# Layer 0's normalised input: rooting x in place, whole h on ScalarE, and products of ones on TensorE while x arrives

**Profile.** The page is one execution under the profiler, slowest core; times in us unless marked ns, Lnnn a source line. Parts: engine busy times, 40 slices in busy tenths (PEclk is TensorE's granted clock), DMA queues, the critical chain, the costliest instruction groups (busy, mean ns, idle before and its releaser), DMA issues.

```text
span 1189.5 us, 19794 instructions
## 1 busy us (share of the span) xinstructions
PE 1154.9 (97%) x7892; PEld 1090.9 (92%) x7892; DVE 610.7 (51%) x1387; ACT 448.8 (38%) x1015; POOL 364.0 (31%) x284
## 2 busy tenths in 40 slices
PE   3989999999999999999999999999999999999997
PEld 2789989989999999999999999998999999999997
DVE  4747766765664533252485354676344452324246
ACT  4433455444453111142354354544445311114233
POOL 1023331154352121223352233124434212222343
PEclk9999999999999999999999999999999999999999
DMA  8613132333310112224451111222211011222235
GB/s 344 221 55 113 67 106 71 106 103 101 119 59 19 36 53 89 91 92 160 139 193 53 62 47 38 79 98 68 65 57 52 28 44 36 89 93 80 101 115 179
DMA packets 41994, 110.56 MB, mean 93 GB/s; under 512 B 5936, under 2 KB 20400, under 8 KB 40624
## 3 DMA queue, kind: packets, MB, share of 16 engines
q1 hardware_dynamic: 37872, 105.38, 25.9%
q10 hardware_dynamic: 4032, 3.93, 0.9%
HBM read 99.08 MB, written 10.22 MB: 92 GB/s over the span
## 4 chain that ended last, share of the span: by engine, by line
PE 90%; DVE 1%; issue 0%; DVEq 0%; ACT 0%; ACTq 0%
PE psum L1145 72%; PE psum L1155 5%; PE psum L1174 5%; PE psum L1163 5%; PE psum L1182 1%; PE psum L1191 1%; PE psum L1200 0%; PE psum L1292 0%; DVE xy L1462 0%; PE psum L186 0%; DVE prob L1621 0%; PE psum L1208 0%; DVE xy L1747 0%; PE psum L1283 0%; PE psum L1284 0%
## 5 line engine op out<-in xcount | busy, mean ns | idle before, releaser
L291 POOL TENSOR_TENSOR w_lo<-w_raw,w_hi 128x512 fp32r<-128x512 f32 x144 | 203.1, 1430 | 643.6 <-ACT w_hi L285 639.1
L1145 PE MATMUL psum<-h_hi,w_hi 128*128 128x384 f32 x1680 | 350.7, 343 | 0.5 <-ACT w_hi L285 0.5
L1145 PE MATMUL psum<-h_lo,w_hi 128*128 128x384 f32 x1680 | 350.0, 340 | 0.0
L1145 PE MATMUL psum<-h_hi,w_lo 128*128 128x384 f32 x1680 | 326.8, 335 | 0.0
L1145 PEld LDWEIGHTS psum<-h_hi,w_hi 128*128 128x128 f32 x1680 | 286.7, 188 | 13.6 <-issue 9.4
L1145 PEld LDWEIGHTS psum<-h_hi,w_lo 128*128 128x128 f32 x1680 | 294.7, 188 | 0.0
L1145 PEld LDWEIGHTS psum<-h_lo,w_hi 128*128 128x128 f32 x1680 | 290.1, 188 | 4.1 <-issue 4.0
L285 ACT CAST w_hi<-w_raw 128x512 fp32r<-128x512 f32 x144 | 82.0, 618 | 163.0 <-PE psum L1145 144.1
L1029 ACT ACTIVATE prob<-prob,stat 128x512 f32<-128x512 f32 (+2 forms) x144 | 96.4, 671 | 84.8 <-DVE stat L1621 84.6
L1631 DVE TENSOR_SCALAR prob<-prob,stat 128x512 f32<-128x512 f32 (+1 forms) x144 | 83.5, 580 | 6.5
L1036 ACT COPY prob<-psum 128x512 f32<-128x512 f32 (+1 forms) x144 | 75.1, 544 | 27.2 <-PE psum L1163 26.7
(11 more groups left out here) (122 smaller groups left out, 1067.8 us busy)
## 6 DMA issues: line engine op xcount, KB each, us to landing
w_raw<-in_w_tiles SPq DMA_DIRECT2D x72, 512.0 KB, 3.3
xy<-in_w_mod SPq DMA_DIRECT2D x32, 512.0 KB, 4.2
table<-in_rpb SPq DMA_DIRECT2D x48, 192.0 KB, 3.4
slots<-in_w_mod SPq DMA_DIRECT2D x8, 1024.0 KB, 6.4
table<-in_w_tiles SPq DMA_DIRECT2D x16, 512.0 KB, 3.5
xy<-in_xT SPq DMA_DIRECT2D x8, 576.0 KB, 8.0
slots<-in_xT SPq DMA_DIRECT2D x8, 384.0 KB, 4.8
x_kept<-xy SPq DMA_DIRECT2D x8, 384.0 KB, 5.2
```

Of the source, the lines that this page charges most:

```text
L291: nc.gpsimd.tensor_tensor(w_lo[:, w % 2, a:b], RAW[raw_at(w)][:, a:b], w_hi[:, w % 2, a:b], ALU.subtract).then_inc(s.lo_ready, 1)
L1145: return nc.tensor.matmul(psum[:, bank, 0:CH], a[:, w % 2, k, :], h[:, k, cols], start=(turn == 0 and k == order[0]), stop=(turn == 2 and ...
```

**Old kernel.**

| what | before |
|---|---|
| time, median of 3 runs (range) | 1189.86 us (1188.18 to 1191.13) |
| profiled execution: time / span | 1191.58 / 1189.5 us |
| TensorE busy (share of the span) | 1154.9 us (97%) |
| VectorE / ScalarE / GpSimd busy | 51% / 38% / 31% |
| mean granted TensorE clock | 0.997 |
| eight row products (16 matmuls, L608) at 46.89 us | 1.07 us |
| granted clock, 60 to 68 us / 70 to 73 us | 1.00 / 0.50 |
| first row of layer 0's later products (L1145) | 74.28 us |

**Reference program.**

```python
def rmsnorm(x, g):
    xf = x.astype(jnp.float32)
    y = xf * lax.rsqrt(jnp.mean(xf * xf, axis=-1, keepdims=True) + EPS)
    return (y * g.astype(jnp.float32)).astype(x.dtype)

def modulate(x, cond, g, w_mod, b_mod):
    mod = jax.nn.silu(cond) @ w_mod + b_mod
    shift, scale, gate = jnp.split(mod[:, None, :], 3, axis=-1)
    return rmsnorm(x, g) * (1 + scale) + shift, gate

def project(x, cond, g, w_mod, b_mod, w_in):
    h, gate = modulate(x, cond, g, w_mod, b_mod)
    return split_proj(h @ w_in), gate
```

**Patch.**

`make_scaled` and `make_low` stay for tile 0. For the tiles behind it VectorE multiplies x by the root in place (`root`), ScalarE makes the high half and then the whole h from it with the scale and the shift (`make_whole`), and VectorE subtracts the two (`subtract_high`). VectorE takes the modulation of k + 1 and roots tile k + 1 before it subtracts for tile k. On TensorE, 34 products of ones go between the arrivals of x's tiles, 8 behind them, and 3 behind `turn_row(1)`; `make_rows(2)` moves behind the spreading of the roots. The loop of projections over k is unchanged.

```diff
--- before.py
+++ after.py
@@ -516,16 +516,11 @@
         first_rstd = slots[:, 6]
         first_scaled = (slots[:, 9], slots[:, 10])
         AHEAD = 3
-        HALVES = ([(slice(0, 2 * CH), 0)], pieces(NCH - 1))
-        ROW_BANK, TURN_BANK, SUM_BANK = 6, 7, 0
-
-        def first_parts(k):
-
-            return [pieces(c) for c in range(NCH)] if k == 0 else HALVES
-
-        def first_count(k, i):
-
-            return sum(len(first_parts(j)) for j in range(k)) + i + 1
+        ROW_BANK, TURN_BANK, SUM_BANK, WARM_BANK = 6, 7, 0, 5
+
+        def first_count(k, i=NCH - 1):
+
+            return i + 1 if k == 0 else NCH + k
 
         def sync_start(sp):
             sp.dma_start(cond_sb, cond).then_inc(consts_in, 16)
@@ -558,11 +553,24 @@
                     act.wait_ge(modT_ready, k - AHEAD + 1)
                 nc.scalar.copy(modrow[:, k % AHEAD], psum[:, ROW_BANK, 0:2 * P]).then_inc(modrow_ready, 1)
 
-            def make_high(k, i):
-                act.wait_ge(signals[0].scaled, first_count(k, i))
-                for cols, cnd in first_parts(k)[i]:
-                    last = nc.scalar.activation(h_hi[:, k, cols], first_scaled[k % 2][:, cols], ACT.Identity,
-                                                bias=mods[:, 0, k, cnd:cnd + 1])
+            def make_high(i):
+                act.wait_ge(signals[0].scaled, first_count(0, i))
+                for cols, cnd in pieces(i):
+                    last = nc.scalar.activation(h_hi[:, 0, cols], first_scaled[0][:, cols], ACT.Identity,
+                                                bias=mods[:, 0, 0, cnd:cnd + 1])
+                last.then_inc(signals[0].h_hi_ready, 1)
+
+            def make_whole(k):
+
+                act.wait_ge(signals[0].scaled, first_count(k))
+                for cols, cnd in ((LAT, 0), (CTX, 1)):
+                    nc.scalar.activation(h_hi[:, k, cols], xy[:, k, cols], ACT.Identity,
+                                         bias=mods[:, 0, k, cnd:cnd + 1], scale=mods[:, 0, KT + k, cnd:cnd + 1])
+                if k >= 2:
+                    act.wait_ge(signals[0].h_lo_ready, first_count(k - 2))
+                for cols, cnd in ((LAT, 0), (CTX, 1)):
+                    last = nc.scalar.activation(first_scaled[k % 2][:, cols], xy[:, k, cols], ACT.Identity,
+                                                bias=mods[:, 0, k, cnd:cnd + 1], scale=mods[:, 0, KT + k, cnd:cnd + 1])
                 last.then_inc(signals[0].h_hi_ready, 1)
 
             act.wait_ge(consts_in, 16 * CONSTS)
@@ -584,11 +592,13 @@
 
             copy_rstd(0)
             copy_rstd(1)
+            make_high(0)
+            copy_rstd(2)
+            make_high(1)
+            make_high(2)
             for k in range(KT):
-                for i in range(len(first_parts(k))):
-                    make_high(k, i)
-                    if k == 0 and i == 0:
-                        copy_rstd(2)
+                if k > 0:
+                    make_whole(k)
                 if k + AHEAD < KT:
                     copy_row(k + AHEAD)
                 if k == KT - 2:
@@ -632,8 +642,8 @@
 
                 if c == 0 and k % 4 == 0:
                     pe.wait_ge(s.lo_ready, k // 4 + 1)
-                if k == 0 or c != 1:
-                    pe.wait_ge(s.h_lo_ready, first_count(k, c if k == 0 else c // 2))
+                if k == 0 or c == 0:
+                    pe.wait_ge(s.h_lo_ready, first_count(k, c))
                 for n in range(2):
                     if k == 0 and n == 1:
                         pe.wait_ge(pro_copied, c + 1)
@@ -655,8 +665,17 @@
                     nc.tensor.matmul(psum[:, SUM_BANK, t:t + 1], squares[:, t * P:(t + 1) * P], ones[:, 0:1],
                                      start=True, stop=True).then_inc(pro_sums, 1)
 
+            def keep_warm(n):
+
+                for _ in range(n):
+                    nc.tensor.matmul(psum[:, WARM_BANK, 0:P], ones[:, :], ones[:, :], start=True, stop=True)
+
+            pe.wait_ge(pro_ones, 1)
+            for k in range(KT):
+                pe.wait_ge(x_in[k], 16)
+                keep_warm(3 if k < 3 else 5)
+            keep_warm(8)
             pe.wait_ge(cond_ready, 1)
-            pe.wait_ge(pro_ones, 1)
             pe.wait_ge(consts_in, 16 * CONSTS)
             make_rows(0)
             sums(0)
@@ -665,9 +684,10 @@
             sums(2)
             make_rows(1)
             turn_row(1)
-            make_rows(2)
+            keep_warm(3)
             for c in range(NCH):
                 spread(c)
+            make_rows(2)
             for k in range(KT):
                 project(k, 0)
                 if k + AHEAD < KT:
@@ -703,24 +723,32 @@
                                             ALU.add, ALU.mult))
                 settle()
 
-            def make_scaled(k, i):
-
-                if k >= 2:
-                    dve.wait_ge(s.h_lo_ready, first_count(k - 2, len(first_parts(k - 2)) - 1))
-                for cols, cnd in first_parts(k)[i]:
-                    last = nc.vector.scalar_tensor_tensor(first_scaled[k % 2][:, cols], xy[:, k, cols],
-                                                          mods[:, 0, KT + k, cnd:cnd + 1], first_rstd[:, cols],
+            def make_scaled(i):
+
+                for cols, cnd in pieces(i):
+                    last = nc.vector.scalar_tensor_tensor(first_scaled[0][:, cols], xy[:, 0, cols],
+                                                          mods[:, 0, KT, cnd:cnd + 1], first_rstd[:, cols],
                                                           ALU.mult, ALU.mult)
                 last.then_inc(s.scaled, 1)
 
-            def make_low(k, i):
-
-                dve.wait_ge(s.h_hi_ready, first_count(k, i))
-                for cols, cnd in first_parts(k)[i]:
-                    last = nc.vector.scalar_tensor_tensor(h_lo[:, k, cols], first_scaled[k % 2][:, cols],
-                                                          mods[:, 0, k, cnd:cnd + 1], h_hi[:, k, cols],
+            def make_low(i):
+
+                dve.wait_ge(s.h_hi_ready, first_count(0, i))
+                for cols, cnd in pieces(i):
+                    last = nc.vector.scalar_tensor_tensor(h_lo[:, 0, cols], first_scaled[0][:, cols],
+                                                          mods[:, 0, 0, cnd:cnd + 1], h_hi[:, 0, cols],
                                                           ALU.add, ALU.subtract)
                 last.then_inc(s.h_lo_ready, 1)
+
+            def root(k):
+
+                nc.vector.tensor_tensor(xy[:, k], xy[:, k], first_rstd, ALU.mult).then_inc(s.scaled, 1)
+
+            def subtract_high(k):
+
+                dve.wait_ge(s.h_hi_ready, first_count(k))
+                nc.vector.tensor_tensor(h_lo[:, k], first_scaled[k % 2], h_hi[:, k], ALU.subtract
+                                        ).then_inc(s.h_lo_ready, 1)
 
             own(nc.vector.memset(silu_c, 0.0))
             nc.vector.memset(ones[:, :], 1.0).then_inc(pro_ones, 1)
@@ -751,17 +779,19 @@
             own(nc.vector.tensor_scalar(ms, psum[:, SUM_BANK, 0:TT], 1.0 / D_MODEL, EPS, ALU.mult, ALU.add))
             settle()
             rsqrt(own, settle, rstd, ms, small[:, 2, 0:TT], small[:, 3, 0:TT], pro_norm[0])
-            for k in range(KT):
-                if k > 0:
-                    take_mods(k)
-                last = len(first_parts(k)) - 1
-                for i in range(last + 1):
-                    if k == 0:
-                        dve.wait_ge(pro_copied, i + 1)
-                    make_scaled(k, i)
-                    if i > 0:
-                        make_low(k, i - 1)
-                make_low(k, last)
+            for i in range(NCH):
+                dve.wait_ge(pro_copied, i + 1)
+                make_scaled(i)
+                if i > 0:
+                    make_low(i - 1)
+            take_mods(1)
+            root(1)
+            make_low(NCH - 1)
+            for k in range(1, KT):
+                if k + 1 < KT:
+                    take_mods(k + 1)
+                    root(k + 1)
+                subtract_high(k)
             settle()
 
         def sync_layer(sp, layer):
```

**After the run.** Slower: a run takes 1.4% more time than it did.

The changed kernel took 1207.70 us (median of 4 runs, 1207.10 to 1208.83) against 1190.49 us for the kernel before (median of 4, 1188.18 to 1191.13): slower, ratio 1.0145, 95% interval 1.0133 to 1.0157.

What follows compares the result with a forecast made beforehand. The prediction took a closed VectorE-TensorE ring of 7.3 us a step to bound the first projections: 5 to 7 us late despite an earlier front, plus 4 us for half clock, giving 1199 us, range 1193 to 1208.

Steps and rivals of the forecast that it cites:

- a closed ring through the turn: First projections: chunks and turn 3.75 us, modulation 0.7, root and subtraction 1.36 each, handover 0.1; 7.3 us a step against 4.7.
- The step without row products: One ring of layer 0's first projections, without row products on TensorE: forecast at 6.1 us.
- the turn is the whole cause: First projections: the forecast named only the ring through TensorE's turn and VectorE, making the last step 5 to 7 us late.
- The front: Before the first projection: sums, rows and spreading give back about 4.6 us; start near 30.5 instead of 35.11 us.
- The half clock in the rings: First projections: TensorE idles 2.6 us in each ring, and products at granted clock 0.50 recur in some; 4 us added.
- the four rings: First projections: four steps with row products at 7.3 us each, from a first whole step's subtraction near 38 us.
- The sum: Last step begins near 76.4 instead of 69.48 us, 5 to 7 us late, plus 4 us for the clock: 1199 us.
- what the stage loses or gains reaches the end whole: Behind the first 75 us TensorE is nearly always busy, so the stage's loss or gain reaches the end whole.
- The way to the other side: First projections: ring not closed, TensorE's 4.7 us a step sets the pace from 30.5 us; about 1182 us; chance of faster 0.07.

Runs made afterwards that it cites:

- the front mended: Changed kernel with both rings open, roots copied ahead of row 2 and eight more products of ones before the turn of row 1: 1189.36 us, ratio 0.9999.
- The four runs of one kernel: Changed kernel, rings closed, with roots copied ahead of row 2 and eight more products of ones before the turn of row 1: median 1205.52 us.

**Why the prediction was right in kind and wrong in size.**

**The cause.** The changed kernel is 17.2 us slower, and 14.3 of that come from the new order in two queues, which makes each step of layer 0's first projections (one step for each of the 8 tiles of x) wait for the step before. VectorE takes the modulation of tile k+1 ahead of the subtraction for tile k, and that modulation is turned by TensorE only behind two chunks of step k-1. ScalarE copies row k+3 ahead of making the whole h of tile k+1, and that row is made by TensorE only within step k. Each way round is about 7.3 us long, where TensorE's own work in a step is 4.6 to 4.7 us. With both taken out of the ring (the turn ahead of the step, the whole h ahead of the copy) the kernel took 1193.42 us instead of 1207.70; with the turn alone 1203.38, with the whole h alone 1207.11. The rest is a front that gave nothing back, with some of the half clock: with the front mended too the kernel took 1189.36 us, as much as the kernel before beside it (1189.40).

**That it would be slower, by a closed ring through the turn.** Right, and the length too: 7.3 us a step were forecast from the time of a chunk, the turn, three small operations and two VectorE passes of 1.36 us, and the trace has 7.26, 7.27 and 7.34 us. The step without row products was forecast at 6.1 and took 6.79; one of the three small operations took 0.99 us there (77.11 to 78.10 us) instead of 0.17, just while GpSimd made a low half of weights (76.80 to 78.08 us).

**That the turn is the whole cause.** Not seen was the second ring, through ScalarE. In the changed kernel's trace it is hidden: ScalarE's whole h is done within 0.05 us of VectorE's root, so VectorE's idle time is all put down to the turn. The forecast time did not suffer from it, because the two are equally long; a repair made by that forecast would have, since opening the forecast ring alone returned 4.3 of 17.2 us. The Trainium skill, in PSUM — Partial Sum Buffer, Engine vs sequencer instructions, says that the queues of ScalarE, VectorE and GpSimd are strict first in, first out. The runs agree: ScalarE stood 4.54 us, until 46.09, in front of a row copy, although the root that the whole h behind it needed was done at 42.36 us; with the two calls swapped it waited 0.53 us for the row.

**The front: the step that failed.** The prediction let sums, rows and spreading give back 4.6 us and the first projection start at 30.5 us. It started at 34.97, 0.14 us earlier than before. TensorE did end the spreading 2.8 us earlier, at 31.04 instead of 33.83, but the first copy of the roots on ScalarE began at 32.38, against 32.53 before. Two things were missed. First, the row products of tile 2 moved behind the spreading on TensorE, but ScalarE's queue still had the copy of row 2 ahead of the copies of the roots, so ScalarE stood 5.59 us, until 32.11, and only then copied the roots. With these copies put ahead the first projection started at 33.06 us. Second, TensorE did not stay at the upper clock: the granted clock fell to 0.50 at about 26 us, while TensorE stood 1.28 us before the turn of row 1, waiting for ScalarE; it was 0.72 from 25 to 31 us, and the spreading took 2.70 us, against 2.17 at a clock of 1.00. With eight more products of ones in that gap, and the copies in the new order, the clock was 1.00 and the first projection started at 31.32 us. That the gap is what brings the clock down is not shown: with the turn alone, the whole h alone, both, or both with the front mended, the clock fell at 23.2 to 23.8 us, ahead of the gap, and in the last of these the eight products filled the gap and the first projection started at 32.25 us. The last 0.8 us to the forecast 30.5 were not recovered by any run.

**The half clock in the rings, 4 us.** The prediction added 4 us for waits that recur with products at half clock behind them. The size was right, with some luck: how many stretches there would be was not worked out, and it differs from run to run (three in the changed kernel, two with the whole h alone, three with the copies put ahead, one of them twice as long). After some of the waits the granted clock fell to 0.50, that is 1.2 GHz, for about 3 us of products of 0.52 us: from 36 to 39, from 67 to 70 and from 81 to 84 us. Against the forecast without it, the first step took 1.22 us more, the four rings 1.40 and the step before the last 1.48, together 4.1. The Trainium skill, in TensorE: Matmul & The Clock Gate, HAM oscillation, describes a kernel whose wait for transfers in every tile makes each tile start slow. The trace agrees in part: waits of 2.41, 2.40 and 2.50 us in front of three successive steps left the first two of them at 2.4 GHz, and the third fell to 1.2 GHz.

**The sum.** The forecast of 1199 us was 9.1 us above the 1189.86 us of the kernel before: 5 to 7 us by the rings, in spite of an earlier front, and 4 by the clock. The last step began at 85.66 us and not at 76.4: 4.47 us by the front, 0.69 by the longer last ring, and 1.22 + 1.40 + 1.48 by the clock, which had been allowed for. Before, it began at 69.48; the last step itself took 1.7 us less than before (3.12 against 4.80), so the later products started 14.5 us late. Another 1.3 us lie behind: among others TensorE waits 0.93 us, at 1159.77 us, for VectorE to add squares. The changed kernel and all six variants of it have this wait and the kernel before has not, though the code there is the same. Two additions of squares took 3.02 us there, against 0.55 and 1.11 before. They lay in a time in which GpSimd made low halves of weights (additions 1156.70 to 1159.72, GpSimd 1156.45 to 1159.30 us), while before the first of them began 0.1 us ahead of GpSimd (1141.73 against 1141.84). That GpSimd slowed them was not tried and stays open. The remaining 1.4 us are between the profiled executions (15.8 us in the span) and the medians (17.2).

**That what the stage loses or gains reaches the end whole.** Nearly. From the later products to the end the changed kernel and its variants take 1.1 to 2.6 us longer than the kernel before; the four with about 2.5 have, besides the 0.93 us wait, about 3 us at a granted clock of 0.50 soon behind it.

**The way to the other side.** The prediction said that without a closed ring the kernel would take about 1182 us. With both rings open and the front mended the later products did start 3.2 us earlier than before, at 71.07 against 74.28 us, but the kernel took 1189.36 us, ratio 0.9999 (0.9989 to 1.0009) to before. Of the 3.2 us, 1.1 are lost behind the later products. About 1.6 belong to the profiled execution of the kernel before, which ran from 70 to 73 us at a granted clock of 0.50; its faster runs seem to be without that: of 13 runs of the kernel before beside this one, those with a mean granted clock of 0.999 took 1187.74 to 1189.40 us and those with 0.997 or 0.998 took 1190.05 to 1191.18. So the change's two parts show no gain in this form. What they would be worth without the waits (0.70 and 1.34 us for the subtraction) and the two stretches at half clock that this kernel still has before its later products is not shown.

**What to carry to other kernels.**

When a loop is skewed so that one engine works a step ahead, follow every engine's queue round the loop and count how many steps lie between a result and its use; a distance of one closes a ring, and the sum round the ring is the step. If the trace shows one wait in such a ring, look what the other engines' last inputs were: a second ring of equal length hides behind the first, and mending one alone shows little (here 4.3 and 0.6 us, both together 14.3). When work is moved on one engine, move the consumer in the other engines' queues with it.

**What the runs showed of the hardware.**

Products of ones on TensorE while it waits for data do bring it to the upper clock early: the first row products took 1.07 us at 20.96 us, where the kernel before needed 1.94 at 19.88. The granted clock that is printed for the kernel before from 20 to 35 us is 1.00 all the same, though its row products took 1.93 to 1.94 us three times there, as long as they do elsewhere at a printed 0.50 (1.93 us at 44.55 us with both rings open); for the start of a trace the lengths of equal products are the better witness. But the upper clock did not stay: in the changed kernel TensorE stood 1.28 us in front of a turn, and the granted clock of 25 to 31 us around it was 0.72. In four of the six variants it fell at 23.2 to 23.8 us, where TensorE had waited only 0.3 us since the products of ones. Waits of 2.3 to 3.2 us in front of the steps were accompanied or followed by the low clock in some steps and not in others. The four runs of one kernel whose mean granted clocks went from 0.995 to 0.988 went from 1202.55 to 1208.98 us with it.
